# Layer end and seam of a two-block fp32 model: squares of the last two tiles summed on TensorE, idle products in the pause, one section from column 15 on

**Profile.** One profiled execution on the slowest core, in us unless ns is written; L12 is line 12 of the kernel. 1 busy time (PEld: TensorE's weight loads), 2 busy tenths in 40 slices (PEclk: granted clock), 3 DMA queues, 4 the chain that ended last, 5 costly groups with the idle time before them and its releaser, 6 DMA issues.

```text
span 3491.2 us, 47486 instructions
## 1 busy us (share of the span) xinstructions
PE 3458.9 (99%) x19896; PEld 2897.9 (83%) x19896; DVE 1489.5 (43%) x2670; ACT 579.1 (17%) x1464; POOL 45.0 (1%) x83
## 2 busy tenths in 40 slices
PE   9999999999999999999999999999999999999999
PEld 7888888888888898888887887877778888888788
DVE  1426631334467452613335726424333357364343
ACT  1012200011011101011000115412120001153111
POOL 1000000000000000000000000000000000000000
PEclk8999999999999999999999999999999999999999
DMA  6443244443534203644435443343344354433342
GB/s 210 144 145 122 99 152 135 146 145 103 157 122 143 74 3 122 210 139 130 145 101 169 144 145 101 93 142 112 132 147 145 101 177 142 139 121 109 122 144 73
DMA packets 436063, 454.29 MB, mean 130 GB/s; under 512 B 25243, under 2 KB 412768, under 8 KB 435328
## 3 DMA queue, kind: packets, MB, share of 16 engines
q1 hardware_dynamic: 433280, 443.96, 40.3%
q0 software_dynamic: 2128, 5.19, 0.4%
q10 hardware_dynamic: 464, 2.42, 0.2%
HBM read 449.46 MB, written 2.10 MB: 129 GB/s over the span
## 4 chain that ended last, share of the span: by engine, by line
PE 98%; DVE 1%; ACT 0%; DMA 0%; issue 0%; DVEq 0%; SPq 0%; ACTq 0%
PE bank L1822 32%; PE bank L284 18%; PE bank L1933 10%; PE bank L370 10%; PE bank L302 5%; PE bank L404 5%; PE bank L1997 3%; PE bank L1491 3%; PE bank L1051 3%; PE bank L1906 1%; PE bank L1984 1%; PE bank L1956 1%; PE bank L1859 0%; PE bank L433 0%; PE bank L576 0%; PE bank L1962 0%
## 5 line engine op out<-in xcount | busy, mean ns | idle before, releaser
L1822 PE MATMUL bank<-xnT,ring 128*128 128x272 f32 (+2 forms) x4992 | 1133.8, 389 | 0.0
L1822 PEld LDWEIGHTS bank<-xnT,ring 128*128 128x128 f32 (+1 forms) x4992 | 941.2, 189 | 178.3 <-issue 0.7
L284 PE MATMUL bank<-xnT,ring 128*128 128x272 f32 (+1 forms) x2816 | 633.2, 388 | 1.6 <-ACT wk L801 1.0
L284 PEld LDWEIGHTS bank<-xnT,ring 128*128 128x128 f32 x2816 | 534.7, 190 | 99.7 <-issue 3.3
L370 PE MATMUL bank<-xnT,ring 128*128 128x256 f32 x1536 | 342.8, 382 | 0.7 <-ACT wk L1225 0.7
L370 PEld LDWEIGHTS bank<-xnT,ring 128*128 128x128 f32 x1536 | 289.8, 190 | 41.0 <-ACT wk L1225 1.1
L1933 PE MATMUL bank<-G,ring 128*128 128x272 f32 (+1 forms) x1024 | 239.4, 388 | 0.0
L1933 PEld LDWEIGHTS bank<-G,ring 128*128 128x128 f32 x1024 | 191.5, 190 | 35.9 <-issue 3.6
L302 PE MATMUL bank<-xnT,ring 128*128 128x272 f32 x768 | 191.3, 405 | 3.5 <-DVE xnT L314 1.9
L302 PEld LDWEIGHTS bank<-xnT,ring 128*128 128x128 f32 x768 | 147.5, 195 | 34.5 <-issue 3.1
L404 PE MATMUL bank<-G,ring 128*128 128x256 f32 x768 | 166.3, 379 | 0.0
(11 more groups left out here) (540 smaller groups left out, 2799.9 us busy)
## 6 DMA issues: line engine op xcount, KB each, us to landing
ring<-in_w_in SPq DMA_DIRECT2D x155, 2048.0 KB, 8.3
ring<-in_w_out SPq DMA_DIRECT2D x32, 2048.0 KB, 8.8
ring<-in_w_br SPq DMA_DIRECT2D x12, 2048.0 KB, 9.1
ring<-in_w_out SPq DMA_DIRECT2D x16, 1024.0 KB, 11.3
ring<-in_w_in SPq DMA_DIRECT2D x3, 1024.0 KB, 10.9
G<-in_x POOLq DMA_DIRECT2D x2, 1024.0 KB, 9.0
wk<-in_pool_w POOLq DMA_DIRECT2D x2, 1024.0 KB, 9.0
ring<-in_w_in SPq DMA_DIRECT2D x4, 512.0 KB, 5.4
```

The source lines that it names most:

```text
L284: mm = pe.matmul(bank[j][:, first:T], ring[:, s, k, j * P:(j + 1) * P], rhs[:, k, first:T], start=(k == 0), stop=(k == KT - 1))
L1822: mm = pe.matmul(out_, ring[:, s, k, c:c + m], xnT[:, k, first:T], start=(k == 0), stop=(k == KT - 1))
```

**Starting point.**

- time, median of 3 runs: 3494.34 us (3493.72 to 3494.38)
- profiled execution: 3493.06 us, span 3491.2 us
- mean granted TensorE clock: 0.994
- PE (TensorE matmul) busy: 3458.9 us, 99% of the span
- DVE (VectorE) busy: 1489.5 us, 43%
- ACT (ScalarE) busy: 579.1 us, 17%
- DMA queue of the weights: 40.3% of 16 engines
- chain that ended last, by engine: PE 98%, DVE 1%

**Task.**

```python
# first block, third branch (receptance r is one section of 1024 columns of w_in)
prev = jnp.pad(m, ((0, 0), (1, 0), (0, 0)))[:, :-1]
m = m + (prev - m) * mu                      # token shift: column t reads column t - 1
r, k, v, wd, ad = jnp.split(m, [w, 2 * w, 3 * w, 3 * w + C_DECAY_RANK], axis=-1)
y = (jnp.einsum('bhtd,bhdv->bhtv', r * jnp.exp(cw), s_mat)
     + jnp.einsum('bhts,bhsv->bhtv', r_b, u) + jnp.einsum('bhts,bhsv->bhtv', r_k, v))

# rmsnorm at the end of a layer (post norm) and at the start of the next (pre norm)
def rmsnorm_2(x, w):
    y = xf * lax.rsqrt(jnp.mean(xf * xf, axis=-1, keepdims=True) + EPS)
    return (y * w.astype(jnp.float32)).astype(x.dtype)
```

**Change tried.** In the third branch of the first block the receptance section multiplies and evicts columns 15 to 271 only, and VectorE sets columns 0 to 14 of its destination to zero. At the end of each of the two layers, VectorE adds up the squares of tiles 0 to 13 only; TensorE sums the accumulated row, the square of tile 14 and that of tile 15 by three products. At the end of the layer that has a successor, TensorE then makes seven products of 256 columns with constants, into bank 1, which nothing reads.

```diff
--- before.py
+++ after.py
@@ -1208,7 +1208,7 @@
             fn(flat(g[5]), flat(g[5]), ACT.Exp, -1.0)
             wait()
             fn(flat(g[3]), flat(g[6]), ACT.Square)
-            section_act(act, 1, g[0])
+            section_act(act, 1, g[0], first=META - 1)
             wait()
             fn(flat(g[4]), flat(g[4]), ACT.Exp)
             wait()
@@ -1318,6 +1318,7 @@
             plus_one_inverse(v, flat(g[5]))
             for j in range(W8):
                 v.tensor_scalar(g[3][:, j, :], full()[:, 0:T], 1e-24, None, ALU.max).then_inc(work_free, 1)
+            v.memset(g[0][:, :, 0:META - 1], 0.0)
             to("rk_in")
             v.wait_ge(proj_free, t0 + 2 + 16 + 2)
             shift(g[0], wk[:], 0)
@@ -2007,8 +2008,14 @@
                 norm_uses.append(work["pe"].n)
                 wait("rms_acc")
                 pe.matmul(b[:, m0:T], ones, acc_own[:, m0:T], start=True, stop=False)
-                wait("rms_sq", KT)
+                wait("rms_sq", KT - 1)
+                pe.matmul(b[:, m0:T], ones, squares[:, KT - 2, m0:T], start=False, stop=False)
+                wait("rms_sq")
                 pe.matmul(b[:, m0:T], ones, squares[:, KT - 1, m0:T], start=False, stop=True).then_inc(work_full, 1)
+                if layer != LAST:
+                    pe.wait_ge(proj_free, tiles["pe"].now(2))
+                    for _ in range(7):
+                        pe.matmul(bank[1][:, 0:2 * P], ones, fc[:, 0:2 * P], start=True, stop=True)
 
             u = work["pe"].n
             banks = [6, 7] + [2 + (u + i) % 4 for i in range(3)] + [0, 1, 2 + (u - 1) % 4]
@@ -2501,7 +2508,7 @@
                     v.wait_ge(proj_full, tiles["dve"].go())
                     v.tensor_tensor(xnT[:, k, m0:T], xnT[:, k, m0:T], bank[k % 2][:, m0:T], ALU.add).then_inc(proj_free, 1)
                     to("b2_in")
-                    if k:
+                    if 0 < k < KT - 1:
                         wait("rms_sq")
                         sq, own = squares[:, k - 1, m0:T], acc_own[:, m0:T]
                         if k == 1:
@@ -2509,8 +2516,9 @@
                         else:
                             v.tensor_tensor(own, own, sq, ALU.add)
                         v.drain()
-                v.nop().then_inc(S["rms_acc"], 1)
-                count["dve"]["rms_sq"].go()
+                    if k == KT - 2:
+                        v.nop().then_inc(S["rms_acc"], 1)
+                count["dve"]["rms_sq"].go(2)
                 work["dve"].go()
                 wait("rms_rstd")
                 for k in range(KT):
@@ -2645,7 +2653,7 @@
             rwkv_low_rank_pe(pe)
             section_pe(pe, 1, xnT)
             rwkv_up_pe(pe)
-            section_pe(pe, 1, xnT)
+            section_pe(pe, 1, xnT, META - 1)
             rwkv_norms_pe(pe)
             section_pe(pe, 1, xnT)
             rwkv_dots_pe(pe)
```

**Forecast.** The prediction took TensorE to bound the kernel and summed 3.0 us (columns), 2.9 (seam) and 0.2 (layer ends) to 6.1 us saved, giving 3488.2 us, between 3486.9 and 3491.2; if the clock still fell, 3491.1 us.

**Outcome.** Run time stayed within half a per cent, down by 0.18%.

| | before | after |
|---|---|---|
| median of 20 runs each | 3489.80 us (3482.08 to 3498.58) | 3483.09 us (3475.31 to 3489.57) |
| ratio of the times | | 0.9982, 95% interval 0.9974 to 0.9991 |
| profiled execution | 3493.06 us, span 3491.2 us | 3489.22 us, span 3487.4 us |
| mean granted clock of it | 0.994 | 0.995 |

The change made the kernel faster by 0.18%, inside the 0.2% that the forecast held the likeliest. That is 6.3 us of 3489.8 (3.1 to 9.1 us by the interval); the medians themselves differ by 6.7 us. The gain was forecast at 6.1 us. The three runs behind the earlier 3494.34 us are among the 20 of the kernel before.

The account below looks back on a forecast made before the run.

Parts of the forecast that it names:

- the 0.2% that the forecast held the likeliest: Whole kernel: time within 0.2% of the kernel before, chance 0.78, against 0.20 for faster and 0.02 for slower.
- The columns: Third branch, receptance section: 15 columns fewer save about 3.0 us, and everything behind starts that much earlier.
- The seam: Between the layers: seven idle products keep the clock at 2.4 GHz, saving 3.0 us, entered in the sum as 2.9.
- perhaps 0.1 us is lost again: Behind the seam: VectorE delivers a tile every 0.93 us against 0.92 us per pair of products, costing perhaps 0.1 us.
- The layer ends: Ends of both layers: ScalarE's last square and table load remain, so about 0.12 us each, not 0.6 or so.
- The forecast's strongest other side: Earlier table load gives 0.6 us at both layer ends, seam and columns in full: 7.2 us, 3487.1 us; chance of faster 0.20.

**Why the gain came near the forecast and the absolute time missed.**

**Main cause of the gain.** The kernel became 0.18% faster (6.3 us, 3.1 to 9.1) because stretches on the chain of waits got shorter, in one trace of each kernel: the receptance section by 3.14 us (58.86 to 55.72), the seam behind the first layer by 2.52 us (25.28 to 22.76, from the second layer's first product to VectorE's first multiplication of line 314), and the two layer ends by 0.12 and 0.07 us (2.38 to 2.26 and 2.30 to 2.23). These are 5.9 us; the timed runs do not tell them apart. That 6.1 us were forecast and 6.3 measured is closer than either the forecast's terms (0.1 us too low for the columns, 0.4 too high for the seam) or an interval of 6 us can bear out: so close a match is partly luck.

**The columns: forecast 3.0, measured 3.14.** The forecast compared a section of 272 columns with one of 256 in the same trace (58.67 and 55.46 us) and took 15 parts of 16. With the full section put back it took 58.86 us again, everything else as in the changed kernel. The chain behind was just moved ahead: 3.10 us at 1045 us and 3.10 us at 1167 us. This section is bound by its products and VectorE has slack behind it (8.50 us idle before the norms, 5.36 in the changed kernel; the new memset took 0.16 us), so the chain kept the whole saving.

**The seam: forecast 2.9, measured 2.52.** The mechanism was right. Before, TensorE idled 3.98 us and then had a granted clock of 0.50, which is 1.2 GHz; with the idle products it idles 1.46 us and stays at 1.00, 2.4 GHz. Without them, all else kept, it idled 4.48 us and products took 0.91 us again instead of 0.46. With three instead of seven it idled 3.2 us and lost the clock too (25.20 us). The Trainium skill, page "TensorE: Matmul & The Clock Gate", Part 1, lists the two states that one sees, 1.2 and 2.4 GHz; the seam shows both, 0.50 and 1.00. The step that was mis-sized by 0.4 us is the tail of this term, "perhaps 0.1 us is lost again" because VectorE delivers a tile every 0.93 us. It does, but one tile in the changed kernel came 1.28 us behind its forerunner, and at full clock TensorE had no slack to hide it. Rows of VectorE's sequencer show that pause as "issue", without a cause:

```profile
2559.75 0.43 issue
2560.17 0.45 DVE hT L2529
```

The same pause of 0.43 us stands in the kernels with three and with no idle products and in the one with the table load moved ahead. It does not stand in the kernel before, nor in the one with the full section put back, which leaves out the memset. Where the clock was at half it was hidden behind TensorE. The four kernels that have it are the four with the memset in VectorE's program; how a memset 1500 us earlier should cause it is not shown, and no run tested it alone. With the full section put back and no such pause the seam took 22.44 us, 2.84 less than before, against the forecast's 2.9.

**The layer ends: forecast 0.12 each, measured 0.12 and 0.07.** The forecast said that the accumulated row leaves the chain but that ScalarE's table load, which follows the last square, becomes what ends last. This held: with the load moved ahead of the square, the stretch from the last addition to the logarithm fell from 2.26 to 1.76 us. The forecast's strongest other side, a layer end that gives the whole 0.6 us, needed that load out of the way, and the change did not move it. The Trainium skill, page "ScalarE: Activation LUTs", section "What ACT_TABLE_LOAD costs", puts one load at about 1283 ns; the trace has 1.28 us. To that it adds a drain of about 1380 ns, which this trace does not show: the next activation follows the load by 0.01 to 0.02 us, and the load begins 0.01 to 0.06 us behind the activation ahead of it.

**The step that failed: the level.** The forecast was 3488.2 us in a range of 3486.9 to 3491.2, got by taking 6.1 us from 3494.34. That number was the median of three runs within 0.7 us of each other, and the step that failed was to take it as the kernel's level, with nothing in the range for its spread. In 20 runs the kernel before took 3482.08 to 3498.58 us with a median of 3489.80. Taken from that, 6.1 us gives 3483.7 us; measured were 3483.09. The range also held only doubts on the terms of the sum, a few us, and none on the level.

**What the level hangs on** is for the most part the granted clock at places that the change does not touch. Over the 20 runs of the changed kernel the span goes with the mean granted clock (correlation -0.95): at 0.999 it was 3473.5 and 3474.8 us, at 0.995 3485.6 to 3487.8. In the six profiled executions (the two kernels and four variants of the changed one) the clock fell to half at 12 to 14 us, for 20.5 us in one, 17.1 in four and not at all in one; near 395 us it was 0 to 6.8 us, near 1285 us 3.4 to 13.6, near 1543 us 0 to 6.8. With the full columns put back the stretch near 1543 us was there (granted clock 0.76 over 14 us), with the narrow ones it was there in one trace of four (3.4 us), and in the kernel before, whose columns are full, not at all, so no part of the change is seen to bring it. The Trainium skill, page "TensorE: Matmul & The Clock Gate", Part 1, says that the number of slow matmuls at the start of one and the same kernel varies between its runs. The six traces, of kernels that start alike, agree: the same 22 opening records took 6.94 to 8.17 us. The fall at 12 to 14 us is another matter. It followed where these records took 6.94 to 7.49 us and TensorE then stood idle for 1.1 to 1.8 us between 9 and 13 us, and it did not come where they took 8.17 us and TensorE stood idle for 0.6 us. That the one brings the other is not shown, and what decides the other stretches stays open.

**What stays open.** The timed runs can't split the gain into its terms: without idle products the ratio was 0.9984 (0.9969 to 0.9999), with three of them 0.9988 (0.9975 to 1.0002), with the full section 0.9992 (0.9977 to 1.0006), and all hold 0.9982. The mean granted clock of the timed runs bears the seam out: 0.9967 in the 40 runs of the three kernels that held the clock there in their trace, 0.9955 in the 51 of the three that lost it. The difference, 0.0012 with a standard error of 0.0003, is worth some 4.3 us of a span of 3484, where 6.8 us at half clock would be 3.4 (both are estimates).

But the sum of the stretches is not borne out run by run. An estimate of the time without any loss of clock is each run's span times its mean clock, which is known to 0.001 only. By it the kernel before had 3470.3 us (31 runs), the changed one 3469.9 (20), the one with the full section 3471.6, with the table load moved 3468.4, without idle products 3467.8 and with three of them 3467.7 (10 each), with standard errors of 0.3 to 0.5. All four with narrow columns lie below the one with the full section. But between the kernel before and the changed one only 0.5 us is seen, where the 5.9 us of the stretches, with the 3.4 of the seam's clock taken out, should leave 2.5. Against that, the changed kernel lost 4.8 us less to the clock, more than the seam's 3.4. So part of the measured 6.3 us may come from a better clock elsewhere, and this stays open.

The value of the seam in an average run is also known only roughly: of three traces that lost the clock there two paid 6.8 us at half clock and one paid 3.4, so against the changed kernel's 22.76 us the idle products were worth 2.5, 2.4 and 1.1 us.

**What to carry to other kernels.**

Price a change by the stretches that it alters in one trace, with landmarks on both sides, and the level by many runs: here three runs agreed to 0.7 us, and twenty spread over 16. Pauses of 3.2 to 4.5 us ahead of dense products cost another 1.1 to 2.5 us behind them here, by half clock. Products that nobody reads avoided that in three traces of three where they ended before the real data came and left a gap of 1.0 to 1.5 us; the timed runs are too wide to show the gain. When a wait is removed, look which one stands right behind it: here a table load of 1.28 us, which sat in line although the engine had been idle 3.24 us before, kept 0.5 of 0.6 us.

**What the runs showed of the hardware that was not expected.**

- Half clock under full load: near 1543 us TensorE was 100% busy by the trace, behind 3.5 us of short products, and its granted clock was still 0.50 for 3.4 us in one trace, 6.8 us in another and not at all in four.
- A clock once full can fall again near the start for 17.1 or 20.5 us, while TensorE is nearly all busy (23.73 of the 25 us from 10 to 35 us in the changed kernel): so in five of six traces, behind pauses of at most 1.14 us each. The sixth lost nothing there and near 395 us, which put its third branch 10.4 us ahead. The view gives the opening products a granted clock of 1.00 in all six, though 8 records began in the window from 5 to 8 us in one trace and 13 in two others, so that 1.00 does not tell their pace.
- After the same kind of pause the low clock lasted 6.8 us (idle 3.98 us), 3.4 us (idle 4.48 us) and 6.8 us (idle 3.2 us): the longer pause had the shorter penalty.
- Both functions of the root have a load of their own, 1.28 us each (before the logarithm at 2546.33 us and before the exponential at 2548.18 us). The second stands on the chain in all six traces, and no run tried to spare it.
